# A hybrid decoder step on eight cores: the input weights by column blocks, other orders of the mixer's pieces, other order of ScalarE in the MLP

## The diff under test

1. w_in comes in nine blocks of 256 columns, all 1,024 rows of them, in the order of BLOCKS: z; r, k, v of head pairs 0 and 1; r, k, v of pairs 2 and 3; the two of u. The conversion of a block is eight instructions of 256 columns and a piece of the order (`wi`), as are those of the small weights (`wl`). The pieces of TensorE wait for their block instead of for all. x and CB go ahead of w_in.
2. The first stage has its own list: z, sig, heads as the blocks come, and no u, band or mixp, which move into slot -1, as do `s_norm` to `s_pmix` of the sample; `s_bh`, `s_sig` go to slot 0. The sample's token row `ptok` now lies where stage 1's products go, so VectorE and GpSimd wait there for its stores (`free_of_sample`). Pieces of the first slots have shifts of their own, and all shifts are new, those of `s_`, `wo` and `w0` for each engine too.
3. In the MLP the sample's eight up pieces become one (`us`): 64 products into one bank, one relu, one square. ScalarE makes `xb` two relus earlier than before (`ACT_MORDER`). VectorE no longer waits for the store of wkv_p, and waits for the stores of x1 only before h2 of tile 4.

In a later stage ScalarE has sig of head pairs 0 to 3 ahead of kk and cum of pair 0; before, sig of pair 3 stood behind cum of pair 0. On SP, `out` of tile 15 now comes ahead of `w0` 14, which issues the last block of the first w_down. The diff, cut to its core (the tables of numbers are left out):

```diff
+WB = 256
+BLOCKS = (2048, 512, 1024, 1536, 768, 1280, 1792, 0, 256)
...
+        DVE_WI = steps("dve_wi", ["c"]); DVE_WL = steps("dve_wl", ["l12a", "l12b", "glo", "poolw"] + [f"rko{hp}" for hp in range(4)])
...
+            norms, us = [(("norm", 2 * st + k), 1.2) for k in range(2)], [(("u", 2 * st + k), 1.8) for k in range(2)]
+            zs = [(("ts", 14 * st), 1.0), (("ts", 14 * st + 1), 1.0)]
+            band, mixp, lora = [(("band", st), 1.2)], [(("mixp", st), 1.0)], [(("lora", st), 0.8)]
+            sigs = [(("sig", 4 * st + hp), 1.0) for hp in range(4)]
...
+            if st:
+                return norms + us + zs + band + lora + sigs + mixp + sum(heads, [])
+            wi = lambda *bs: [(("wi", b), 1.0) for b in bs]
+            return (norms + wi(0) + zs + wi(1) + lora + [(("wl", 0), 1.0)] + sigs + wi(2) + heads[0][:4] + wi(3) + heads[0][4:] + heads[1] + [(("wl", 1), 1.0)]
+                    + wi(4, 5, 6) + heads[2] + heads[3] + wi(7, 8))
...
+        SAMPLE = {-1: [("s_norm", 0)] + [("s_tok", k) for k in range(5)] + [("s_tr", 0), ("s_z", 0), ("s_lora", 0), ("s_pool", 0), ("s_pmix", 0)], 0: [("s_bh", 0), ("s_sig", 0), ("s_kk", 0)],
...
+        POOL0 = [(("u", 0), 1.8), (("u", 1), 1.8), (("band", 0), 1.2), (("mixp", 0), 1.0)]
+        spread(-1, POOL0)
...
+        for p in SAMPLE[-1]:
+            PLACE[p] = 0.5 * PLACE[p] - 0.5
...
+        FIRST = {p for p in PLACE if PLACE[p] < 1}
...
-                MORDER += d[:1] + [("h2", NTILE)] + d[1:2] + ups(0, 1) + d[2:3] + h2(2)[:2] + d[3:] + h2(2)[2:3] + [("sdn", 0)] + h2(2)[3:]
+                MORDER += d[:1] + [("h2", NTILE)] + d[1:2] + [("us", 0)] + d[2:3] + h2(2)[:2] + d[3:] + h2(2)[2:] + [("sdn", 0)]
             else:
-                MORDER += ups(fb, 0) + d[:2] + ups(fb, 1) + d[2:] + [("sdn", fb)]
+                MORDER += ups(fb, 0) + d[:2] + [("us", fb)] + d[2:] + [("sdn", fb)]
...
+        ACT_MORDER = list(MORDER)
+        for j, p in enumerate(MORDER):
+            if p[0] == "h2" and MORDER[j - 1][0] == "up":
+                ACT_MORDER[j - 2:j + 1] = [p] + ACT_MORDER[j - 2:j]
...
+        def free_of_sample(eng):
+            eng.wait_ge(*PE_STR.at(0, "t")); eng.wait_ge(*PE_SPOOL.at(0, "d")); eng.wait_ge(*d_shs.at(1)); eng.wait_ge(*d_pls.at(2))
...
-            for c in range(8):
-                if c >= 3:
-                    sp.wait_ge(*DVE_LOAD.at(0, f"wi{c - 3}"))
...
+            for b, c0 in enumerate(BLOCKS):
+                if b >= 3:
+                    sp.wait_ge(*DVE_WI.at(b - 3, "c"))
+                sp.dma_start(out=stgw[b % 3][:], in_=w_in_d[:, c0:c0 + WB].rearrange("(c p) n -> p c n", p=128)).then_inc(d_stg[b % 3].sem, 16)
...
+                elif p[0] == "us":
+                    fb = p[1]
+                    if fb == 0:
+                        pe.wait_ge(*DVE_H2.at(H2_AT[NTILE], "h"))
+                    pb = PS[open_in(plan, p)]
+                    for fc in range(8):
+                        for c in range(8):
+                            o = pe.matmul(pb[:, fc * NS:(fc + 1) * NS], lhsT=WUP[fb % 2][:, c, fc * 128:(fc + 1) * 128], rhs=H2Ts[:, c, 0:NS], start=(c == 0), stop=(c == 7))
...
-                        pe.wait_ge(*DVE_LOAD.at(0, "wi7")); pe.wait_ge(*DVE_SN.at(0, "hT"))
+                        pe.wait_ge(*DVE_WI.at(8, "c")); pe.wait_ge(*DVE_SN.at(0, "hT"))
...
+                    if st == 0 and (m == 0 or m >= 2 and (m - 2) // 3 % 2 == 0):
+                        pe.wait_ge(*DVE_WI.at(0 if m == 0 else 1 + (m - 2) % 3 + (m - 2) // 6 * 3, "c"))
...
+                        if st == 1 and hp == 0:
+                            free_of_sample(dve)
...
+                elif kind == "wi":
+                    for c in range(8):
+                        o = dve.tensor_scalar(out=WIN[:, c, BLOCKS[i]:BLOCKS[i] + WB], in0=stgw[i % 3][:, c, :], scalar1=G1(c), scalar2=None, op0=ALU.mult)
+                        if c == 0:
+                            o._wait_ge(*d_stg[i % 3].at(i // 3 + 1))
+                    o.then_inc(DVE_WI.sem, 1)
...
+                    if i == 3:
+                        dve.wait_ge(*DVE_SPOOL.at(0, "spl")); dve.wait_ge(*d_sga.at(3))
...
-            dve.wait_ge(*DVE_END.at(0, "rs")); dve.wait_ge(*d_wkvp.at(4)); dve.wait_ge(*d_pout.at(1)); dve.wait_ge(*d_shp.at(1))
+            dve.wait_ge(*DVE_END.at(0, "rs")); dve.wait_ge(*d_pout.at(1)); dve.wait_ge(*d_shp.at(1))
             for p in MORDER:
+                if p == ("h2", 4):
+                    dve.wait_ge(*d_xs1[0].at(NTILE // 2)); dve.wait_ge(*d_xs1[1].at(NTILE // 2))
...
+            for p in ACT_MORDER:
...
+                    act.activation(out=rls[:, :], in_=PS[BM.bank(p)][:, 0:8 * NS], func=AF.Relu)._wait_ge(*PE_US.at(p[1], "p")).then_inc(ACT_US.sem, 1)
...
```

More of the change, by code:

```diff
@@ L408, in front @@
         def front(st):
[L409 to L413, removed]
-            out += [(("sig", 4 * st + hp), 1.0) for hp in range(4)] + [(("mixp", st), 1.0)]
+            norms, us = [(("norm", 2 * st + k), 1.2) for k in range(2)], [(("u", 2 * st + k), 1.8) for k in range(2)]
+            zs = [(("ts", 14 * st), 1.0), (("ts", 14 * st + 1), 1.0)]
+            band, mixp, lora = [(("band", st), 1.2)], [(("mixp", st), 1.0)], [(("lora", st), 0.8)]
+            sigs = [(("sig", 4 * st + hp), 1.0) for hp in range(4)]
+            heads = []
             for hp in range(4):
                 n, i = 14 * st + 2 + 3 * hp, 4 * st + hp
-                out += [(("ts", n), 1.0), (("ts", n + 1), 1.0), (("kk", i), 0.9), (("cum", i), 1.0), (("ts", n + 2), 1.0), (("pre", i), 2.4)]
-            return out
+                heads += [[(("ts", n), 1.0), (("ts", n + 1), 1.0), (("kk", i), 0.9), (("cum", i), 1.0), (("ts", n + 2), 1.0), (("pre", i), 2.4)]]
+            if st:
[3 more added lines that the diff above has]
+                    + wi(4, 5, 6) + heads[2] + heads[3] + wi(7, 8))
         local = lambda ti: [(("tr", ti), 1.5), (("amat", ti), 3.5)] + [(("neu", ti, lv), 1.7 if lv < 4 else 1.0) for lv in range(6)]
@@ L461, in build_program @@
         PLACE[("rs", 0)] = 99.0
+        FIRST = {p for p in PLACE if PLACE[p] < 1}
         def shifted(p):
             kind, i = p[0], p[1]
[L465 removed]
+            if kind[:2] == "s_" or kind in ("wo", "w0", "plt", "fin", "rs", "xl", "h2", "up", "wi", "wl"):
                 return p
[L467 removed]
+            if p in FIRST:
+                return ("first",) + p
+            if kind in ("neu", "nev"):
@@ L468, in shifted @@
                 return (kind, p[2])
-            return (kind, i % {"norm": 2, "u": 2, "ts": 14, "sig": 4, "kk": 4, "cum": 4, "pre": 4, "x": 2, "sa": 2, "m": 2}.get(kind, 1))
+            return (kind, i % {"norm": 2, "nt": 2, "u": 2, "ts": 14, "sig": 4, "kk": 4, "cum": 4, "pre": 4, "x": 2, "sa": 2, "m": 2}.get(kind, 1))
         SHIFT = {
-            ("norm", 0): 0.03, ("norm", 1): -0.062,
-            ("s_tok", 0): 0.047, ("s_tok", 1): 0.002, ("s_tok", 2): 0.009, ("s_tok", 3): 0.015, ("s_tok", 4): -0.002,
@@ new lines, in build_program @@
+            ("norm", 0): -0.092, ("norm", 1): -0.161,
+            ("out", 0): -0.045,
+            ("plt", 0): 0.189,
+            ("pre", 0): 0.064, ("pre", 1): 0.019, ("pre", 2): -0.084, ("pre", 3): -0.142,
+            ("rs", 0): 1.536,
+            ("s_bh", 0): 1.066,
+            ("s_gn", 0): 0.918,
+            ("s_kk", 0): -0.067,
+            ("s_lora", 0): 0.523,
+            ("s_norm", 0): 0.001,
+            ("s_out", 0): 0.967,
+            ("s_pmix", 0): 0.519,
+            ("s_pool", 0): 0.141,
```

438 lines of the change are left out of this document (249 added, 189 removed), and 57 rows, old and new, of tables (LATER, SHIFT).

## The computation

```
u | r k v zw za zg = split(proj)            # 512 | 512 512 512 64 64 128
d   = mean of trailing 2/4/8/16 rows of u - u;   pool = (d @ pool_w) * pool_scale
p   = p + (shift(p) - p) * mu               # the RWKV columns, token shift
decay = exp(-exp(w_log(tanh(zw) @ w_up)));  a = sigmoid(a0 + za @ a_up);  g = sigmoid(zg) @ g_up
kk  = normalise(k * k_k);  k = k * (1 + (a - 1) * k_a)
S_t = S * decay + (S @ -kk) (kk * a)^T + v k^T;   y_t = S_t @ r        # per head, 64 x 64
y   = (groupnorm(y) + bonus) * g
x   = x + concat(pool, y) @ w_out
x   = x + square(relu(rmsnorm(x) @ w_up)) @ w_down;   y = rmsnorm(x)
```

## Where the time went without the edit

| | us |
|---|---|
| median of three runs | 1133.04 (1129.57 to 1155.95) |
| profiled execution | 1139.71 |
| its span, slowest core (spans of all cores) | 1138.2 (1126.1 to 1138.2) |
| TensorE, VectorE, ScalarE, GpSimd busy | 949.4, 648.0, 561.8, 186.8 |

### Its profile

How to read it: one execution, slowest core, us unless ns; L and a number is a source line. 1 busy time by engine, 2 the same in 40 slices (tenths; PEclk the granted TensorE clock), 3 DMA queues, 4 the chain that set the end, 5 groups by cost and what they waited for, 6 DMA issues and landing times.

```text
span 1138.2 us, 28651 instructions; the slowest of 8 cores (1126.1 to 1138.2 us)
## 1 busy us (share of the span) xinstructions
PE 949.4 (83%) x11749; PEld 548.9 (48%) x11824; DVE 648.0 (57%) x1264; ACT 561.8 (49%) x1136; POOL 186.8 (16%) x247
## 2 busy tenths in 40 slices
PE   0276789788888889798667878799999999999996
PEld 0054556556565656565444344344444454444442
DVE  1345687979788896968664244434433443334544
ACT  3066878777786978877435331431231124113432
POOL 0022133535344442423110000000000000000000
PEclk9997889899898999999877989999999999999998
DMA  8811231021212121010455631322240223001121
GB/s 246 289 42 44 86 113 59 26 90 39 95 58 94 58 76 50 24 41 22 132 187 181 213 112 56 128 94 75 78 145 1 74 59 128 1 1 75 72 79 74
DMA packets 30107, 99.94 MB, mean 88 GB/s; under 512 B 5356, under 2 KB 6282, under 8 KB 28938
## 3 DMA queue, kind: packets, MB, share of 16 engines
q1 hardware_dynamic: 29978, 98.11, 26.3%
HBM read 78.71 MB, written 19.85 MB: 87 GB/s over the span
## 4 chain that ended last, share of the span: by engine, by line
PE 60%; DVE 12%; ACT 11%; issue 8%; DMA 7%; SPq 1%; POOL 1%; ACTq 0%; DVEq 0%; POOLq 0%
PE ps L907 20%; PE ps L933 18%; PE ps L1044 6%; DMA stgw<-w_in 3%; PE ps L1216 3%; PE ps L1006 2%; DMA stgm<-w_up 2%; PE ps L1058 1%; ACT TMP L1579 1%; DVE UB L1356 1%; PE ps L1121 1%; PE ps L1114 1%; DVE QB L1361 1%; DMA wkv_p<-BHR 1%; ACT LW L1618 1%
## 5 line engine op out<-in xcount | busy, mean ns | idle before, releaser
L907 PE MATMUL ps<-H2T,WUP 128*128 128x512 bf16 x1002 | 234.7, 393 | 3.9 <-DVE H2T L1269 2.6
L933 PE MATMUL ps<-WDN,actT 128*128 128x512 bf16 x1001 | 225.7, 383 | 3.1 <-ACT rl L1547 1.9
L1547 ACT ACTIVATE rl<-ps 128x512 bf16<-128x512 f32 (+1 forms) x160 | 80.5, 514 | 294.6 <-PE ps L907 288.6
L907 PEld LDWEIGHTS ps<-H2T,WUP 128*128 128x128 bf16 x1024 | 102.3, 101 | 130.1 <-issue 35.3
L933 PEld LDWEIGHTS ps<-WDN,actT 128*128 128x128 bf16 x1024 | 100.5, 99 | 122.9 <-issue 5.0
L1514 DVE SCALAR_TENSOR_TENSOR X<-ps,rs,X 128x512 f32<-128x512 f32 x128 | 94.6, 748 | 104.9 <-PE ps L933 93.7
L1282 DVE TENSOR_TENSOR actT<-rl 128x512 bf16<-128x512 bf16 x128 | 54.1, 425 | 155.0 <-ACT rl L1547 154.9
L1044 PE MATMUL ps<-hT,WIN 128*128 128x257 bf16 x896 | 125.7, 291 | 5.6 <-DVE VBF L1316 2.2
L1044 PEld LDWEIGHTS ps<-hT,WIN 128*128 128x128 bf16 x896 | 87.6, 104 | 28.4 <-DVE VBF L1316 3.8
L1579 ACT ACTIVATE TMP<-ps,pder 128x256 f32<-128x256 f32 x112 | 53.3, 477 | 41.6 <-PE ps L1044 41.2
L1361 DVE TENSOR_TENSOR QB<-ps,QB 128x512 bf16<-128x512 f32 x80 | 54.7, 683 | 7.5 <-PE ps L1133 7.2
(11 more groups left out here) (263 smaller groups left out, 1686.6 us busy)
## 6 DMA issues: line engine op xcount, KB each, us to landing
stgm<-w_up SPq DMA_DIRECT2D x32, 512.0 KB, 3.8
stgm<-w_down SPq DMA_DIRECT2D x32, 512.0 KB, 3.9
stgw<-w_in SPq DMA_DIRECT2D x8, 1152.0 KB, 14.4
...
```

The costliest lines, as they stand in the source:

```text
L907: o = pe.matmul(pb[:, 0:ncols], lhsT=WUP[fb % 2][:, c, fc * 128:(fc + 1) * 128], rhs=rhs, start=(c == 0), stop=(c == 7))
L933: o = pe.matmul(pb[:, :], lhsT=actT[:, fc, k * 128:(k + 1) * 128], rhs=WDN[fb % 2][:, fc, dh * 512:(dh + 1) * 512], start=(fc == 0), stop= ...
L1547: act.activation(out=rl[o % 2][:, 0:ncols], in_=PS[plan.bank(p)][:, 0:ncols], func=AF.Relu)._wait_ge(*PE_UP.at(o, "p")).then_inc(ACT_UP.se ...
```

## Expected

It took hand-overs between in-order engines to bound the six stages, matmuls the MLP, and waiting for all of w_in the start. Gains 33 + 10 + 18 = 61 took 1139.71 to 1078.7, less 6.7 to the median: 1072 us, range 1047 to 1106.

## Measured

The edit saved 4.3% of the run time.

The changed kernel takes 1082.19 us (median of four runs, 1080.81 to 1086.40), the kernel before 1132.3 beside it: a ratio of 0.957, interval 0.953 to 0.961. (Some executions of any of these kernels are several per cent longer, at a lower clock on the cores of one die; ratios leave them out.) Forecast were 1072 and a range of 1047 to 1106. The profiled execution took 1081.27, its span is 1079.7 (core 4). Nor did the gain come where the sum had it.

The account below looks back on a forecast made before the run.

Parts of the forecast that it names:

- the start: Load of w_in and stages 0 and 1: loading by columns ends stage 1 at 133 instead of 165.8, gain 33 us.
- the orders: Six stages: 12 fewer table loads, 7.7 us certain to leave the chain, and 2 more from re-sorting; gain 10 us.
- the MLP: MLP: VectorE's wait for wkv_p and TensorE's waits for xb go; gain 18 us, ends 20 and 6.
- its dear end, 53: Load of w_in: at 239 GB/s throughout, block 8 lands at 53 us instead of the 47 taken.
- The terms put at nothing: Stage 1 and state steps: waits for stores of the sample's row, and S0's store and reload, cost nothing.
- xb: MLP's first half: made two relus earlier on ScalarE, xb no longer keeps TensorE waiting; 13.1 us go, at worst half.
- wkv_p: MLP's start: without VectorE's wait for this store 6.9 us of TensorE's idleness go, first dn 1.9 later; net 5.
- (a): Rival: small pieces slow or stage 1 takes moved work in full; start 16, orders none, MLP 16: 1101 us, chance 0.17.
- (b): Rival: in the six stages the orders hand over better by a third of the idle time, 25: 1055 us, chance 0.23.
- (c): Rival: load not in parts, 1 KB pieces at 170 GB/s, block 8 at 74, start gains 5: 1112 us, chance 0.05.
- (d): Rival on TensorE's clock: the six stages and MLP run at about 0.85, 97 us more: 1169 us, chance 0.03.

Follow-up runs that it names:

- l_1k: The kernel before with each row block of w_in loaded in three transfers, in pieces of 1 KB instead of 9 KB rows: 1134.85 us against 1132.2 (1.002).
- s_stg4: The changed kernel with a fourth staging buffer for w_in, orders as they are: 1083.01 us (0.954 of the kernel before).
- s_act: The changed kernel with the fourth staging buffer and blocks 7 and 8 of w_in converted by ScalarE: 1085.49 us (0.960 of the kernel before).
- s_tok1: The changed kernel with one of eight matmuls in each of the sample's five projections, the rest left out: 1080.58 us (0.954 of the kernel before).
- t_before: The kernel before with sig of head pair 3 right behind sig of pair 2 in stages 2 to 7, 12 table loads fewer: 1133.41 us against 1134.12 (0.9985).
- t_after: The changed kernel with sig of head pair 3 behind cum of pair 0 again in stages 2 to 7, 12 more table loads: 1100.52 us (0.972).
- m_wkvp: The changed kernel with VectorE's wait for the store of wkv_p ahead of the MLP put back: 1090.12 us (0.963 of the kernel before).
- p_after: The changed kernel with GpSimd's four products per head pair cut to 16 of 256 columns in stages 2 to 7, the rest left out: 1069.51 us (0.943).

## Looking back

### Why the forecast came out, and which of its steps did not

**The time** fell into the range and the rival on the clock did not happen: 0.98 in the six stages, 1.00 in the MLP. The sum was 61 and the kernel gained 50, and it is that near by luck: by the medians the start was put too high by 20 and the orders by 5.5, the MLP too low by 9, and 6 came from the tail, which had no term. The profiled execution of before stood 6.7 us above the median, and the forecast took those off the end; the lower clock of cores 4 to 7 in its MLP is enough to explain them.

**The start: forecast 33 (16 to 38), measured 11.9 (13.3 by the medians).** The term failed at two steps. Block 8's conversion started at 54.4 instead of 47 (45 to 53). Most of that is the load: block 8 landed at 53.8, behind 13.4 MB at 249 GB/s on the mean. The forecast had 12.6 MB, and 311 GB/s after 20 us, the rate of core 6, where the median of the eight was 285; its dear end, 53, is what came. Of the 7 us the pieces of 1 KB are 2 (l_1k). Behind the load comes VectorE's line, 0.6 us on this core and 1.9 on the median. I had put the conversions inside the time of the load by VectorE's busy time; each took 2.2 us (one 3.5, beside GpSimd), less than the 2.8 assumed, but in VectorE's line they stand behind pieces that wait for ScalarE's TMP, and so for TensorE. Of the 20 us between 20 and 40 it was idle 7.9, nearly all of it so (waits of VectorE in that stretch; the first of the two for Z began before 20):

```profile
DVE VBF L1455 <- ACT TMP L1749: 3.6, 1, 3.6
DVE Z L1455 <- ACT TMP L1749: 3.5, 2, 2.6
DVE Rb L1455 <- ACT TMP L1749: 2.6, 1, 2.6
```

Then it was busy 16.57 of 16.60. A mean of 10.4 us in 40 said that there was room, not that the pieces come in time. A fourth buffer alone moved neither limit (s_stg4), and conversions on ScalarE only moved the queue (s_act); no run lifts both limits without setting up a third.

From that conversion to pre:3 were forecast 18 and are 18.7 (54.4 to 73.1). That the number fits is in part luck: u:0 took 3.6 us instead of 1.7, at a granted clock of 0.71, and TensorE stood 2.7 us for norm:2 ahead of kk:3.

Then stage 1: its work was forecast well, 60 us of TensorE against 61.1, but not its length, 68 (66.6 to 76) against 80.8. I divided by the steady stages' share, 0.86, and then took most of the moved work as filling idle time. The share came out at 0.76, which is the 50.6 of 66.6 that stage 1 had before; at that share 60 are 79. The idle time of stage 1 lies in its second part, behind the first tile's system, and the moved work went ahead of it; s_tok1 shows 6.2 of 6.7 us of it on the chain. The terms put at nothing held: no engine waits there for the sample's stores, and S0 costs one wait of 0.9 us in the six stages.

**The orders: forecast 10 (25 to -10), measured 4.2 (4.5 by the medians).** The number of loads (19) was right. Wrong was that the 7.7 us of a load that is on the chain in every stage are "certain": taken away in the old order they were worth 0 (t_before), put back in the new one 17.5 (t_after). The chain of waits names one path; another of about the same length must have stood beside it, over KK as far as the waits tell. What no term had: the new orders put VectorE's two-input products beside GpSimd's, VectorE is busy 15 us longer, and GpSimd's products cost 13.3 us instead of 7.6. I had weighed that for the conversions of the load only, with the earlier trace rows in hand; and there the agreement in size is loose, as the long conversion grew by 0.37 us while Mf had 0.56 still to run. Putting the 12 loads back took 17.5, 1.46 each, near the 1.28 of the row. The Trainium skill's drain ("ScalarE: Activation LUTs", section "What ACT_TABLE_LOAD costs") would make 2.66 each, and the runs do not bear it out here.

**The tail** had no term and gave 6.9 (5.7 by the medians). Its clock went from 0.80 to 0.86; how much of the gain that is was not tried.

**The MLP: forecast 18 (6 to 20), measured 27 on cores 0 to 3 and 35.5 on the slowest.** xb: 13, measured 14.4. wkv_p: 6.9 less 1.9, net 5; the later first dn was right (2.3), but the halt costs 9.2 in m_wkvp, 7.1 of them the wait and some 2 the slower clock with it, which was not in the term; and the row of 6.9 was that of core 6, while cores 0 to 3 halted for 9.0 to 10.8. One bank for the sample: nothing, and about 1 is left for it. The rest, some 8, is the lower clock that cores 4 to 7 had in the profiled execution of before: core 0 ran the same work at 1.00.

**The rivals.** (a) was near at the start (16), as stage 1 did take the moved work in full, and wrong on the MLP (16); (b), orders better by a third of the idle time, did not come; (c) fell: the blocks came in parts at 258 GB/s, and its 170 had no row; (d) went the other way.

**Still open:** the third interval of the six, from 275.8 to 345.5, lasts 69.7 us where the others last 59 to 63. It does so in every variant of the changed kernel but t_after (73) and p_after (66), so GpSimd is a part of it, and what the rest is was not tried.
